# Where ScalarE copies the next gate weights in the mixing loop of block 2

### What does this kernel compute?

```python
proj = jnp.einsum("bsd,dp->bsp", xn, w_in[l]) + b_in[l]
q, k, v, cb, cc, cx, ga, gc = jnp.split(proj, splits, axis=-1)
attn = sliding_window_attention(q, k, v, sinks[l])            # 512 wide
conv = cb * causal_depthwise_conv(cc * cx, conv_w[l])         # 512 wide
merged = (jax.nn.sigmoid(ga) * jnp.einsum("bsc,cd->bsd", attn, w_attn_branch[l])
          + jax.nn.sigmoid(gc) * jnp.einsum("bsc,cd->bsd", conv, w_conv_branch[l]))
h = h + jnp.einsum("bsd,de->bse", merged, w_out[l])
```

### What was edited?

In the loop over chunks 1 to 6, ScalarE makes the high part of each half of the next gate panel just ahead of the sigmoid of the same block, where before it made both halves behind the two sigmoids. The first and the last chunk of the mixing, which stand outside the loop, are as before.

```diff
-            def gate_pair(m, behind=2):
+            def gate_pair(m, behind=2, n=None):
                 for e in range(2):
+                    if n is not None:
+                        ahead(n, (MIX2 + 1) % 2, [e])
                     wait_apart(evacuated, 2 * MIX2 + 4 * m + behind + 1 + e)
                     act.activation(gates[:, e, :], gates[:, e, :], ACT.Sigmoid,
                                    bias=col("b_in", 18 + KC * e + m)).then_inc(gate_done, 1)
...
             ahead(MIX2 + 1, (MIX2 + 1) % 2)
             with act.Fori(1, KC - 1) as i:
                 ahead(MIX2 + 2 * i, MIX2 % 2)
-                gate_pair(i)
-                ahead(MIX2 + 1 + 2 * i, (MIX2 + 1) % 2)
+                gate_pair(i, n=MIX2 + 1 + 2 * i)
             ahead(OUT2 - 2, OUT2 % 2)
```

### What did one profiled run look like?

The page is one execution under the profiler, slowest core; times in us unless marked ns, Lnnn a source line. Parts: engine busy times, 40 slices in busy tenths (PEclk is TensorE's granted clock), DMA queues, the critical chain, the costliest instruction groups (busy, mean ns, idle before and its releaser), DMA issues.

```text
span 1233.9 us, 16768 instructions
## 1 busy us (share of the span) xinstructions
PE 1210.8 (98%) x5704; PEld 989.3 (80%) x5704; DVE 613.6 (50%) x844; ACT 489.5 (40%) x725; POOL 549.0 (44%) x312
## 2 busy tenths in 40 slices
PE   7998999999999999999999999999999999999998
PEld 6776678888888888888877887788888888888888
DVE  4786974432134313466387422266777236632652
ACT  5445544443222212335365432344455223422434
POOL 4831233544444354455423545655455444444433
PEclk9998999999999999999999999999999999999999
DMA  8421112423333233234321223433233323332321
GB/s 223 129 71 50 52 53 84 118 87 102 102 87 101 86 103 102 76 94 118 88 69 35 78 76 102 119 120 112 77 99 104 104 86 102 102 103 87 88 65 69
DMA packets 219090, 114.76 MB, mean 93 GB/s; under 512 B 4171, under 2 KB 216865, under 8 KB 219041
## 3 DMA queue, kind: packets, MB, share of 16 engines
q1 hardware_dynamic: 219025, 114.10, 31.6%
q10 hardware_dynamic: 16, 0.00, 0.0%
HBM read 111.99 MB, written 2.10 MB: 92 GB/s over the span
## 4 chain that ended last, share of the span: by engine, by line
issue 41%; PE 38%; POOL 19%; POOLq 0%; DMA 0%; ACT 0%; DVE 0%; SPq 0%; ACTq 0%
PE ps L1288 34%; POOL w_lo L532 19%; PE ps L1594 3%; DMA mid<-in_x 0%; POOL w_lo L551 0%; PE ps L1585 0%; PE ps L1339 0%; POOLq L593 0%; POOLq L530 0%; PE ps L1317 0%; ACT h_hi L649 0%; DVE xT L909 0%; SPq L430 0%; ACT w_hi L618 0%; ACT w_hi L645 0%
## 5 line engine op out<-in xcount | busy, mean ns | idle before, releaser
L532 POOL TENSOR_TENSOR w_lo<-w_stage,w_hi 128x1024 fp32r<-128x1024 f32 x216 | 528.3, 2456 | 655.3 <-ACT w_hi L618 655.2
L1288 PE MATMUL ps<-h_hi,w_hi 128*128 128x512 f32 x1104 | 437.6, 396 | 5.2 <-ACT rms L675 2.4
L1288 PE MATMUL ps<-h_hi,w_lo 128*128 128x512 f32 x1104 | 430.8, 390 | 0.0
L1288 PE MATMUL ps<-h_lo,w_hi 128*128 128x512 f32 x1104 | 430.5, 390 | 0.0
L618 ACT ACTIVATE w_hi<-w_stage 128x1024 fp32r<-128x1024 f32 x216 | 225.3, 1056 | 368.0 <-PE ps L1288 361.4
L1288 PEld LDWEIGHTS ps<-h_hi,w_hi 128*128 128x128 f32 x1104 | 207.8, 188 | 55.3 <-issue 8.3
L1288 PEld LDWEIGHTS ps<-h_hi,w_lo 128*128 128x128 f32 x1104 | 207.6, 188 | 44.2
L1288 PEld LDWEIGHTS ps<-h_lo,w_hi 128*128 128x128 f32 x1104 | 207.8, 188 | 43.5 <-issue 1.7
L877 DVE TENSOR_TENSOR mid<-ps,rs 128x512 f32<-128x512 f32 x130 | 88.1, 686 | 233.8 <-PE ps L1288 233.7
L1288 PE MATMUL ps<-g_hi,w_hi 128*128 128x512 f32 x496 | 194.4, 392 | 0.7 <-DVE g_lo L1087 0.7
L1288 PE MATMUL ps<-g_hi,w_lo 128*128 128x512 f32 x496 | 193.0, 389 | 0.0
(11 more groups left out here) (155 smaller groups left out, 819.4 us busy)
## 6 DMA issues: line engine op xcount, KB each, us to landing
w_stage<-in_w_up SPq DMA_DIRECT2D x66, 512.0 KB, 3.8
w_stage<-in_w_in SPq DMA_DIRECT2D x48, 512.0 KB, 3.9
w_stage<-in_w_down SPq DMA_DIRECT2D x32, 512.0 KB, 3.6
w_stage<-in_w_gate SPq DMA_DIRECT2D x22, 512.0 KB, 3.8
w_stage<-in_w_out SPq DMA_DIRECT2D x16, 512.0 KB, 3.7
w_stage<-in_w_down SPq DMA_DIRECT2D x16, 384.0 KB, 3.1
mid<-in_x SPq DMA_DIRECT2D x8, 256.0 KB, 5.6
w_stage<-in_w_attn_branch SPq DMA_DIRECT2D x8, 256.0 KB, 2.6
```

Of the source, the lines that this page charges most:

```text
L532: pool.tensor_tensor(w_lo[:, s, c], w_stage[:, s, c], low_of(w_hi[:, s, c]), ALU.subtract).then_inc(w_lo_ready, 1)
L1288: ins = pe.matmul(bank(par if banks is None else banks, m), a, b, start=first and i == 0, stop=last and i == 2)
```

### How long did it take before?

| what | value |
|---|---|
| time, median of 3 runs | 1234.51 us |
| time of the profiled execution | 1235.68 us |
| its span | 1233.9 us |
| TensorE matmul busy | 1210.8 us (98%) |
| VectorE busy | 613.6 us (50%) |
| ScalarE busy | 489.5 us (40%) |
| GpSimd busy | 549.0 us (44%) |
| granted TensorE clock, mean | 0.997 |
| ScalarE copy to `w_hi`, 128x1024 | 216 times, 1056 ns each |
| GpSimd `w_lo`, 128x1024 | 216 times, 2456 ns each |
| the stretch 736.80 to 753.60 us: TensorE, VectorE, ScalarE, GpSimd busy | 16.62, 4.75, 5.37, 9.87 us |

### What happened to the run time?

Run time stayed within half a per cent, down by 0.28%.

The changed kernel takes 1232.95 us, the median of 13 runs (1231.58 to 1234.33). The kernel before took 1236.14 us in runs beside it, and the ratio is 0.9972, with a 95% interval of 0.9964 to 0.9981. On 1236.14 us that is 3.5 us less (2.3 to 4.5 us). One of the 13 runs of the kernel before, of 1514.64 us, was a slow one and stands outside the ratio. The profiled execution took 1233.21 us, with a span of 1231.4 us.

The account below looks back on a forecast made before the run. TensorE was taken to bound block 2's mixing, with one gap per loop pass. Closing 0.48 us in six passes gives 2.9 us, so 1234.5 - 2.9 = 1231.6 us, range 1230.3 to 1233.8.

Parts of the forecast that it names:

- a gain within 0.3%: Whole kernel: time within 0.3% of before, chance 0.79; 0.24% less expected, 1231.6 us against 1234.5 us.
- 0.48 us per pass: Block 2's mixing loop: 16.80 us between first gate matmuls less 16.32 us of matmuls; closing it six times saves 2.9 us.
- the gap ended a chain: Mixing loop: evacuation at 735.60, sigmoid 736.50, first-half copy 737.13, GpSimd's low part from 738.26, then TensorE at 741.18 us.
- the first half is what counts: Next gate weights: the first half's copy can run near 730.2 us; TensorE wants the second half 5.44 us later.
- the first low part takes about 2.47 us: GpSimd before the change: four low parts in 9.87 us, the first ending near 740.7 us, at the edge of 741.18.
- the first low part would end about 7 us early: GpSimd with the change: first-half copy near 730.2 us, its low part ending near 734 us.
- each sigmoid would start 0.2 to 0.5 us later: ScalarE in the loop: each sigmoid runs behind a weight copy and so starts some 0.2 to 0.5 us later.
- VectorE's products are not waited for: Mixing loop: TensorE does not wait for the products that read the sigmoids; VectorE idles over a microsecond per pass.
- nothing behind the loop gives it back: Code behind the loop is unchanged and TensorE stays close to full, so the 2.9 us arrives at the end.

### Why was the prediction right?

The main cause of the gain is shown: in each of the six passes of the loop TensorE no longer starts the gate panel late. Before, the first gate matmul came 0.34 us late and the stream then took about 0.14 us to refill, so a pass took 16.80 us; after, it takes 16.32 us, which is 3 x 5.44 us of matmuls and nothing else. Counted with the last refill, TensorE's trace lost 2.94 us between the loop's first gate panel and the end of the last one. The measured time fell from 1236.14 to 1232.95 us, ratio 0.9972 (0.9964 to 0.9981), a gain within 0.3%, as was thought likeliest.

- **That 0.48 us per pass would go, 2.9 us in all.** The prediction took the price from the distance between two first gate matmuls less the matmuls' own time, and not from the 0.2 us per pass that the view of waits lists (1.1 us in all). The trace confirms the distance: 2.94 us. Going by the listed wait would have given less than half.
- **That the gap ended a chain: second gate block evacuated, sigmoid, copy of the next weights' first half, low part on GpSimd, first gate matmul.** This held. With one more 1.05 us copy put into that chain in the old order the kernel took 1239.49 us against 1235.7 us, and a pass grew by 0.55 us. With the same copy in the new order a pass stayed at 16.32 us and the time at 1232.77 us; there it ran while ScalarE had nothing to do, so it shows that ScalarE's load is not the cause, and no more.
- **That the first half is what counts and TensorE wants the second one later.** This held. With only the first half ahead of its sigmoid the kernel took 1231.78 us (ratio 0.9968) with the same passes of 16.32 us.
- **That the first low part takes about 2.47 us and ends near 740.7 us, at the edge of the matmul's 741.18 us.** This was the step that was wrong. The 2.47 us was the mean of a block of four. With it the low part would have ended at 740.73 us, 0.11 us ahead of the 740.84 us at which the matmul was due, so the chain as predicted explained next to none of the 0.48 us. In the trace the first low part took 2.80 us, because VectorE's sum of the two products was at work when GpSimd began, and it ended at 741.06 us, 0.12 us ahead of the matmul. Those 0.4 us are more than the 0.34 us by which the matmul came late. With the sum held back until this low part was done, and ScalarE's order as before, the low part took 2.40 us, a pass 16.40 us, and the kernel 1233.72 us against 1235.99 us (ratio 0.9979). So the gap had two conditions, a chain that starts late and a collision in it, and taking away either one closes it, the first wholly, the second by 0.40 of 0.48 us. That moving the copies would have been enough without the end of the collision is an estimate: every kernel that moved the copies also lost the collision, and the one with the least room (0.71 us) would have kept 0.32 us with the longer low part. The sum of the prediction came out the same, since it measured the gap from outside.
- **That the first low part would end about 7 us early.** It ends at 733.71 us for a matmul at 740.85 us. That distance is far more than needed: with both copies behind the second evacuation but ahead of the second sigmoid, the low part ended 0.71 us ahead and a pass took 16.32 us as well.
- **That each sigmoid would start 0.2 to 0.5 us later, and VectorE's products are not waited for.** That nobody waits for the products held; the delay was over-sized. Counted from the evacuation of its block, the first sigmoid started 0.97 us behind it after and 0.91 us before, so the delay was under 0.1 us. The prediction did not see that VectorE would be stretched: two of its operations per pass went from 0.69 to 2.39 and 2.67 us, and its total from 613.6 to 630.0 us. This fell into idle time. With only the first half early these operations were at 0.69 us again and the passes were no shorter.
- **That nothing behind the loop gives it back.** This held. From the first matmul behind the mixing's last gate panel (819.43 us before, 817.01 us after) to the end of the span are 414.5 us before and 414.4 us after.

The predicted 1231.6 us was counted from a median of 1234.51 us; in the later runs the kernel before had a median of 1236.14 us, and the difference of 3.2 us between the two medians fits the 2.9 us within the interval of 2.3 to 4.5 us. What of the 0.3 us between them is more than scatter can't be told from these runs.

### What carries over to other kernels?

A wait of 0.2 us in the list of waits can hide a gap of 0.48 us: measure from one pass to the next and take off the engine's own work, then multiply by the passes. Before moving a whole chain, look at each of its links by itself rather than at the mean of a merged row; a link that is longer than its equals may be held up by another engine, and holding that engine's operation back can be nearly as good, as it was here. An operation that another engine waits for should go ahead of one that nobody waits for, and once it has enough to spare, more distance brings nothing: here 0.71 us were as good as 7 us.

### What did the runs show of the hardware?

VectorE and GpSimd hold each other up when VectorE reads both inputs from SBUF, and the one that starts second pays. (SBUF holds this kernel's tiles, PSUM the results of its matmuls.) Before, GpSimd's low part began 0.17 us behind VectorE's sum and took 2.80 instead of 2.40 us. After, VectorE's product began at 737.32 us inside a low part of 736.75 to 739.16 us, and ended at 739.71 us, 0.55 us behind it; the sum did the same with the next one (742.52 against 741.97 us). The profile books the whole of it as busy time, 2.39 and 2.67 us, where 0.69 us is usual. What GpSimd pays follows the overlap, and a short one is free: a low part that began 0.15 us before VectorE's operation ended took 2.41 us, one at 0.24 us 2.50 us, one at 0.33 us 2.59 us, and one at 0.52 us 2.80 us. VectorE's copies out of PSUM, two in 1.29 us from 742.96 us, ran at their usual pace (0.69 us for one before) within a low part of 742.19 to 744.78 us.

The Trainium skill, in "SBUF — State Buffer", section "Who interferes with whom", says that a VectorE instruction with two SBUF inputs contends with a GpSimd instruction that reads SBUF, and "Issue order, not op shape, decides who blocks." Both orders are in these traces, 0.40 us on GpSimd in the one and 1.7 to 2.0 us on VectorE in the other, and both agree. The Trainium skill, in "SBUF — State Buffer", section "Summary: rules for kernel authors", says of such a pair "Schedule whichever is off the critical path". In this case VectorE's sum was off that path, and starting the sum behind the low part gave 0.9979 of the time.

TensorE's late start costs beyond its wait. Behind a first gate matmul that waited, a gate panel took 11.01 us (741.18 to 752.19 us) against 10.88 us, that first matmul shows 0.49 us instead of 0.39 us, and the next one starts 0.33 us behind it instead of 0.23 us.
